# Two gate projections of a hybrid decoder step: one after the other, or alternating between two partition groups of PSUM

**Profiler page.** One profiled execution on the slowest core, in us unless ns is written; L12 is line 12 of the kernel. 1 busy time (PEld: TensorE's weight loads), 2 busy tenths in 40 slices (PEclk: granted clock), 3 DMA queues, 4 the chain that ended last, 5 costly groups with the idle time before them and its releaser, 6 DMA issues.

```text
span 2527.9 us, 38575 instructions; the slowest of 8 cores (2514.1 to 2527.9 us)
## 1 busy us (share of the span) xinstructions
PE 2050.0 (81%) x12706; PEld 1096.1 (43%) x12706; DVE 1105.3 (44%) x2618; ACT 927.8 (37%) x2118; POOL 620.6 (25%) x886
## 2 busy tenths in 40 slices
PE   3788874567885999999958888675678779999998
PEld 2455542233433544545435555432334344545453
DVE  2577774457434121121336777643574332120306
ACT  2565652254436211212035565413545361202033
POOL 3232330110004423324132333202000142415051
PEclk8798986779997999999979898776789889999999
DMA  9200037566446131401070000575554441404013
GB/s 217 42 1 2 1 60 140 151 196 209 135 139 100 26 50 18 65 3 17 1 115 1 1 2 1 101 159 146 197 184 158 117 77 17 67 1 68 1 18 134
DMA packets 120779, 198.18 MB, mean 78 GB/s; under 512 B 11110, under 2 KB 73510, under 8 KB 120588
## 3 DMA queue, kind: packets, MB, share of 16 engines
q0 software_dynamic: 49120, 63.74, 16.2%
q1 hardware_dynamic: 69164, 127.79, 15.9%
q10 hardware_dynamic: 2304, 4.20, 0.6%
HBM read 237.54 MB, written 22.04 MB: 103 GB/s over the span
## 4 chain that ended last, share of the span: by engine, by line
PE 61%; DVE 14%; issue 8%; DMA 7%; ACT 5%; POOL 2%; another core or an unknown queue 1%; ACTq 1%; DVEq 1%; SPq 0%; POOLq 0%
PE PS L2037 19%; PE PS L2022 17%; PE PS L684 5%; PE PS L1606 4%; PE PS L1624 3%; DVE hn L462 3%; DVE cacc L857 3%; PE PS L472 2%; DMA Win<-w_in 1%; DMA KV<-ck 1%; PE PS L525 1%; PE PS L537 1%; DVE KV L1920 1%; PE PS L1719 1%; ACT hn L449 1%
## 5 line engine op out<-in xcount | busy, mean ns | idle before, releaser
L2037 PE MATMUL PS<-Wdn,aT 128*128 128x512 bf16 (+1 forms) x2176 | 471.7, 379 | 14.8 <-POOL aT L2147 14.8
L2096 DVE TENSOR_TENSOR xP<-PS,xP 128x512 f32<-128x512 f32 x256 | 176.9, 691 | 680.8 <-PE PS L2037 680.8
L2022 PE MATMUL PS<-hfT,Wup 128*128 128x416 bf16 (+1 forms) x2560 | 460.7, 342 | 1.8 <-ACT hfT L479 1.8
L2063 ACT ACTIVATE rl<-PS 128x416 f32<-128x416 f32 (+1 forms) x320 | 164.5, 514 | 635.8 <-PE PS L2022 633.4
L2022 PEld LDWEIGHTS PS<-hfT,Wup 128*128 128x128 bf16 x2560 | 250.8, 99 | 200.3 <-issue 12.0
L2037 PEld LDWEIGHTS PS<-Wdn,aT 128*128 128x128 bf16 (+1 forms) x2176 | 210.7, 97 | 275.0 <-issue 21.1
L2147 POOL TENSOR_TENSOR aT<-rl 128x416 bf16<-128x416 f32 (+1 forms) x320 | 281.6, 881 | 156.4 <-ACT rl L2063 156.0
L472 PE MATMUL PS<-identb,hn 128*128 128x128 bf16 (+1 forms) x848 | 99.9, 253 | 178.9 <-DVE hn L462 122.3
L2118 POOL DMA_DIRECT2D Wup<-w_up x16 | 14.9, 935 | 687.8 <-DVEq L431 448.8
L472 PEld LDWEIGHTS PS<-identb,hn 128*128 128x128 bf16 (+1 forms) x848 | 65.8, 112 | 227.0 <-issue 222.4
L684 PE MATMUL PS<-Wout,hT 128*128 128x512 bf16 x512 | 146.9, 441 | 0.0
(11 more groups left out here) (312 smaller groups left out, 2862.1 us busy)
## 6 DMA issues: line engine op xcount, KB each, us to landing
KV<-ck SPq DMA_DIRECT2D x32, 1024.0 KB, 7.4
KV<-cv SPq DMA_DIRECT2D x32, 1024.0 KB, 5.0
qb<-hqd SPq DMA_DIRECT2D x32, 512.0 KB, 5.0
Wup<-w_up POOLq DMA_DIRECT2D x16, 1024.0 KB, 10.8
Wdn<-w_down POOLq DMA_DIRECT2D x16, 1024.0 KB, 19.5
xP<-xp SPq DMA_DIRECT2D x8, 1024.0 KB, 18.1
Win<-w_in POOLq DMA_DIRECT2D x8, 1024.0 KB, 29.1
y_p<-yo SPq DMA_DIRECT2D x16, 512.0 KB, 2.6
```

What stands on the lines that cost most here:

```text
L2022: ins = e.matmul(ps[:, 0:t1 - t0], lhsT=Wup[:, c % 3, kk, fc * 128:(fc + 1) * 128], rhs=hfT[:, kk, t0:t1], start=kk == 0, stop=kk == 7)
L2037: ins = e.matmul(ps[0:rows, :], lhsT=aT[:, fc, j * 128:j * 128 + rows], rhs=Wdn[:, (2 * fq + fc // 4) % 3, fc % 4, hf * 512:(hf + 1) * 512 ...
L2063: e.activation(out=rl[:, q % 2, 0:t1 - t0], in_=PS[:, i % 6, 0:t1 - t0], func=AF.Relu).then_inc(s_ff[i % 6], 1)
L2096: e.tensor_tensor(out=xv, in0=PS[0:ffn_rows(j), i % 6, :], in1=xv, op=ALU.add).then_inc(s_ff[i % 6], 1)
```

**Timings so far.**

| what | value |
|---|---|
| time, median of 3 runs (lowest to highest) | 2540.32 us (2535.33 to 2545.74) |
| profiled execution: span of the slowest core | 2527.9 us |
| spans of the 8 cores | 2514.1 to 2527.9 us |
| busy: PE, DVE, ACT, POOL | 81%, 44%, 37%, 25% |
| chain that ended last: PE, DVE, issue, DMA | 61%, 14%, 8%, 7% |
| of it the gates' matmuls, L525 | 1% |
| L525, 256 matmuls: shortest, median, longest | 271, 273, 421 ns |
| one stretch of the mixer, 171 to 212 us: PE, DVE, ACT, POOL busy | 34.75, 30.51, 24.09, 12.71 us of 41.00 |
| granted TensorE clock in that stretch | 0.88 |

**Computes.**

```python
h = _rmsnorm(x, g_mix)
proj = h @ w_in                                   # 1024 -> 2056 columns
z_gm, xm, o_pre, ig_pre, fg_pre = jnp.split(proj, [c0, c1, c2, c3], axis=-1)
conv_act = silu(causal_conv(xm))                  # feeds q and k of the mLSTM
ig = ig_pre + ml_b_i                              # input gates, 4 columns
lf = log_sigmoid(fg_pre + ml_b_f)                 # forget gates, 4 columns
h, C, n, m = mlstm(q, k, v, ig, lf)               # chunkwise, running-max stabiliser
```

**Patch.** The gates' matmuls loop over the contraction outside and the two gates inside. The input gates' result stays in partitions 0 to 3 of the bank; the forget gates' result moves from the second 256 columns of the same partitions to partitions 32 to 35, first 256 columns. ScalarE reads it from there.

```diff
             ps = fill(RG)
             e.wait_ge(s_hT, 2 * (l * N_PER + N_MIX + GT * g + GT))
-            for q in range(2):
-                for k in range(8):
-                    if g == 0 and q == 0 and k == 0:
-                        e.wait_ge(s_win["g"], 16 * (l + 1))
-                    ins = e.matmul(ps[0:4, q * GW:(q + 1) * GW], lhsT=Win[:, k, 2048 + 4 * q:2052 + 4 * q], rhs=hx[:, k, :],
+            for k in range(8):
+                if g == 0 and k == 0:
+                    e.wait_ge(s_win["g"], 16 * (l + 1))
+                for q in range(2):
+                    ins = e.matmul(ps[32 * q:32 * q + 4, 0:GW], lhsT=Win[:, k, 2048 + 4 * q:2052 + 4 * q], rhs=hx[:, k, :],
                                    start=k == 0, stop=k == 7)
             ins.then_inc(s_rfull, 1)
...
             ps = full(RG)
             e.activation(out=Gm[:, 0, :], in_=ps[0:4, 0:GW], func=AF.Identity, bias=bif[:, 0:1])
-            e.activation(out=Gm[:, 1, :], in_=ps[0:4, GW:2 * GW], func=AF.Identity, bias=bif[:, 1:2]).then_inc(freed(RG), 1)
+            e.activation(out=Gm[:, 1, :], in_=ps[32:36, 0:GW], func=AF.Identity, bias=bif[:, 1:2]).then_inc(freed(RG), 1)
```

**After the run.** Run time stayed within half a per cent, down by 0.44%.

| | before | after |
|---|---|---|
| time, median of 13 runs each | 2534.33 us | 2525.72 us |
| ratio, 95% interval | 1 | 0.9956 (0.9939 to 0.9974) |
| profiled execution, slowest core | 2527.9 us | 2528.0 us |
| median of its cores, die 0 and die 1 | 2520.4, 2522.8 us | 2512.6, 2512.9 us |
| PE (TensorE) busy, slowest core | 2050.0 us | 2038.6 us |

The medians are of all runs; the ratio is of those alone in which neither die was slowed by a lower clock, and a trace in which one die was is read on the other. The ratio is worth 0.0044 x 2534 = 11 us (6.6 to 15.5). The slowest cores of the two profiled executions don't show it, the medians of the dies do, by 8 and 10 us: a single span says little about a difference of 0.4%.

The account below looks back on a forecast made before the run. The chain of waits through the mixer's gates and in-order TensorE was taken as the bound; 14 x 0.7 + 2 x 0.9, about 11 us, gave 2529 us, between 2519 and 2540.

Parts of the forecast that it names:

- That not all is gained, because the x projection then waits for VectorE to empty the other bank: Mixer, each group: VectorE frees the other bank at 169.79, so the x projection starts near 169.9 instead of 170.61.
- 0.7 us for each of 14 groups: Mixer gates, groups after a layer's first: x projection starts near 169.9 instead of 170.61, a gain of 0.7 us each.
- 0.9 us or more for each first group: Mixer gates, first group of a layer: no VectorE read is ahead, so the full 0.9 us or more is gained.
- A longer low-clock stretch as the way to slower, one more block of eight matmuls in each of 14 groups, 24 us: Mixer: shorter gates shift one more block of eight into low clock; 14 groups lose 24 us; about 2553 us; slower 0.09.

**Why the prediction was right.**

Foretold were 2529 us, from 2540.32 us (the median of 3 runs), and a gain of about 11 us; measured were 2525.72 us, from 2534.33, and a ratio of 0.9956, 11 us (6.6 to 15.5). The main cause: in each group of 256 tokens, eight a layer, neighbouring gate matmuls now go to two different column groups of TensorE (their results to different groups of 32 PSUM partitions) and run at the same time, two every 109 ns where it was one, and the gates stood on the chain of waits. From the gates' start to the matmuls behind them, the x projection (L537), groups 2 to 8 of the two layers took 28.5 us before and take 18.5 us now. The stretches of seven groups, from the first to the last group's scaling of the values, fell by 10.0 us too, 576.3 to 566.3 us. By layers the two don't agree as well (5.0 us of the gates and 3.6 of the stretch in layer 1, 5.0 and 6.4 in layer 2): other things moved by 1.4 us each way, and that they cancel is luck.

- **That not all is gained, because the x projection then waits for VectorE to empty the other bank.** Right for groups 3 to 8: the chain now runs through that read, which ends 1.1 us after the gates' start. With only two of the sixteen gate matmuls left, these six groups still took 7.4 us per layer from the gates' start to the x projection, the same as after the change. Not so in the second group of each layer, whose gates run at the lower clock: there they are still on the chain.
- **0.7 us for each of 14 groups.** Right in sum (9.8 us), mis-sized in its parts. In groups 3 to 8 the x projection started 1.84 us after the gates before and 1.24 after, a gain of 0.60 us: it starts 0.14 us after VectorE's end, not 0.1, and the prediction had subtracted from the chain's start of the x projection, 170.61, where the timeline has 170.54. In the second group, at the lower clock, the same distance fell from about 3.2 to 1.80 us, 1.4 us. Together 12 x 0.60 + 2 x 1.4 = 10.0 us; that the small and the large parts make up for each other is luck.
- **0.9 us or more for each first group.** This step failed: the 1.8 us are in the foretold sum (14 x 0.7 + 2 x 0.9 is 11.6 us, called 11) and did not reach the second group. The first group's gates fell from 3.50 to 1.80 us, but from their start to the second group's gates it was 32.1 us in layer 2 before and after, and 54.8 and then 59.9 us in layer 1 (medians of the cores). In layer 1 TensorE waits behind the gates for weights on their way from memory. Its timeline of the kernel before, layer 1, core 3, and then after:

```profile
30.46 3.57 PE L525 MATMUL PS<-hT,Win 128*4 128x256 bf16 x16 [0.94 <-ACT hT L479]
...
44.51 5.30 PE L546 MATMUL PS<-Win,hT 128*128 128x512 bf16 x16 [2.54 <-DMA Win<-w_in]
...
61.40 3.57 PE L557 MATMUL PS<-hT,Win 128*128 128x256 bf16 x16 [11.59 <-DMA Win<-w_in]
```

```profile
32.09 1.87 PE L525 MATMUL PS<-hT,Win 128*4 128x256 bf16 x16 [0.94 <-ACT hT L479]
...
47.48 6.07 PE L546 MATMUL PS<-Win,hT 128*128 128x512 bf16 x16 [5.38 <-DMA Win<-w_in]
...
67.45 3.57 PE L557 MATMUL PS<-hT,Win 128*128 128x256 bf16 x16 [13.91 <-DMA Win<-w_in]
```

  The 1.7 us that the gates give up turn into idle time before the next weights. That the weights landed later in this execution as well is not explained: the stretch was 55.3 us in the kernel with two gate matmuls, where such an effect of shorter gates should have been larger. In layer 2 only three of the cores before and five after wait for weights there, and with two gate matmuls the stretch was 30.5 us: the weights are not the whole reason, and the rest stays open.
- **A longer low-clock stretch as the way to slower, one more block of eight matmuls in each of 14 groups, 24 us.** It did not come: over the seven groups the granted clock was 0.88 and 0.89 before, and 0.88 and 0.89 after (mean of the cores, layer 1 and 2).

**What to carry to other kernels.**

Small matmuls that fill few columns of the array (four here) are worth spreading over partition groups of PSUM, with neighbours in the program in different groups; a loop of the same kernel that does so already gives the pace to expect, by distances between starts and not by durations. The gain is the part of the chain up to the next wait, so look up what else the following instruction waits for (here the other bank's reader, 1.1 us after the gates' start) before counting the whole. Don't count a time that is saved ahead of a wait for weights from memory: the 1.7 us of layer 1's first group came back as idle time.

**What the runs showed of the hardware that was not expected.**

Their starts were four single ones, four pairs and four single ones, in all 16 groups of tokens on all 8 cores. Whether the overlap at such a seam is always four matmuls, or depends on their size or number, was not measured.
